# Steps 0 and 1 of an expert loop written out, ranking moved to mid-step, and 16 unread matmuls before the last routing counts

## What was changed

It does eight things.

1. PE: `project_tensor` hands out `unread(n)`, which issues n matmuls of 512 columns that nobody reads. The 20 that there were stay; 16 more stand between step 1's transposes and the counts of the last group. These counts now come ahead of the first `first_part`, and no longer behind it.
2. ACT: the copy `parts` of the last tile's logits (`both_parts`), step 1's `x_hi`, and the exponential of the last group no longer stand behind splits of expert 0's weights.
3. SP: `load(3)` is issued with `load(2)`, ahead of expert 1's weights and of the wait for gates. Steps 0 and 1 are written out; step 1 issues `load(4)`, `store(0)`, `load_gate(4)` and the halves of expert 2, and no plan entry is read for that. Expert 2's w2 is loaded in step 2.
4. DVE and ACT, step 1 written out: `h_lo(0)`, `hidden(1)`, `x_lo(2)`, `h_lo(1)`, `x_lo(3)`, `evict(0)`, then both halves of `lo13` of expert 1; ACT accordingly. No plan is read in it. Before, `h_lo(1)` and `x_lo(3)` were the start of step 2.
5. `lo2` and `hi2` of expert 1 are in step 2.
6. DVE, in steps 2 and 3: `hidden(s)` comes ahead of both halves of a split.
7. The ranking: `later_experts` in step 2, `ranks` in mid-step 4 ahead of `evict`, `slots` at the end of step 4, `records` and `needed` in mid-step 5, `count_pairs` in mid-step 6. PE's `count_later` is at the end of step 3 (before: 1), its matmul for `need` at the start of step 6 (before: 5). POOL scatters the records in steps 5 and 6.
8. `plan_steps` no longer makes a split of its own for step 1: four instructions become two, and the result is one link shorter.

```diff
@@ project_tensor
             pe.wait_ge(s_s, NT - 1)
-            for i in range(20):
-                pe.matmul(ps_m[NT % 2][:, 0:512], y_lo[(NT - 1) % 2][:, 0], wo_lo[:, 0, 0:512], start=True, stop=True)
+            def unread(n):
+                for i in range(n):
+                    pe.matmul(ps_m[NT % 2][:, 0:512], y_lo[(NT - 1) % 2][:, 0], wo_lo[:, 0, 0:512], start=True, stop=True)
+
+            unread(20)
             scores(NT - 2)
...
@@ project_scalar
-            between()
             both_parts(NT - 1)
@@ expert_sync
             def step(s, par, h, left, tiles):
+                if early(s, 1):
+                    load_gate(3, 1, 1, rows[1])
+                    return
                 if left == 3:
                     row = load(s + 3, 1 - par)
+                if early(s, 2):
+                    store(0, 0)
+                    load_gate(4, 0, 2, row)
+                    next_weights(sp, 2, rest=False)
+                    return
+                if early(s, 3):
+                    next_weights(sp, 2, ())
...
-            ahead = load(2, 0)
+            rows = [load(2, 0), load(3, 1)]
             next_weights(sp, 1)
             sp.wait_ge(rt.s_gl, 16 * TOPK * (NT - GROUPED[LAST - 1][0]))
-            load_gate(2, 0, 1, ahead)
+            load_gate(2, 0, 1, rows[0])
@@ expert_tensor
-                if isinstance(s, int) and s == 1:
+                if isinstance(s, int) and s == 3:
                     count_later()
...
-            project_tensor(pe, ahead)
+            unread = project_tensor(pe, ahead)
             turn(1, 1, 0, squares[:, 0])
+            unread(16)
+            rt.counts(pe, LAST, ps_c, squares[:, 1], squares[:, 2])
             pe.wait_ge(ew.s_13hi, 2)
             first_part(0, xt_hi, w13_hi, s_xhi, 1)
-            rt.counts(pe, LAST, ps_c, squares[:, 1], squares[:, 2])
@@ expert_scalar, step
+                if early(s, 2):
+                    h_hi(0)
+                    act.wait_ge(s_hid, 1)
+                    act.activation(sil[:], ps_h[1][:, 0:FE], ACT.Silu).then_inc(s_sil, 1)
+                    x_hi(2, 0)
+                    residual(2, 0, 1)
+                    h_hi(1)
+                    x_hi(3, 1)
+                    residual(3, 1, 1)
+                    ew.hi13(act, 1, second)
+                    act.wait_ge(s_sil, 2)
+                    return
...
+                if early(s, 3):
+                    ew.hi2(act, 1, second)
...
-            project_scalar(act, lambda: x_hi(0, 0), lambda: ew.hi13(act, 0, first, (0,)))
+            project_scalar(act, lambda: x_hi(0, 0))
+            x_hi(1, 1)
+            ew.hi13(act, 0, first, (0,))
+            rt.gate_exp(act, LAST)
             ew.hi13(act, 0, first, (1,))
-            x_hi(1, 1)
-            rt.gate_exp(act, LAST)
@@ expert_vector, step
+                if early(s, 2):
+                    h_lo(0)
+                    hidden(1, 1, 0)
+                    x_lo(2, 0)
+                    h_lo(1)
+                    x_lo(3, 1)
+                    evict(0, 0, 0)
+                    ew.lo13(dve, 1, second)
+                    dve.wait_ge(s_hid, 2)
+                    return
...
-                h_lo(s - 1)
-                if left:
-                    x_lo(s + 1, 1 - par)
+                if not early(s, 3):
+                    h_lo(s - 1)
+                    if left:
+                        x_lo(s + 1, 1 - par)
...
-                with dve.If(split):
-                    ew.lo13(dve, expert + 1, at, (0,))
-                hidden(s, par, h)
-                with dve.If(split):
-                    ew.lo13(dve, expert + 1, at, (1,))
+                if early(s, 4):
+                    hidden(s, par, h)
+                    if s == 2:
+                        ew.lo2(dve, 1, second)
+                    with dve.If(split):
+                        ew.lo13(dve, expert + 1, at)
+                else:
+                    ...
+                if isinstance(s, int) and s == 4:
+                    ranks()
+                if isinstance(s, int) and s == 5:
+                    records()
+                    needed()
+                if isinstance(s, int) and s == 6:
+                    count_pairs()
                 evict(s - 1, 1 - par, h - (1 - par))
                 with dve.If(split):
                     ew.lo2(dve, expert + 1, at)
-                if isinstance(s, int) and s == 1:
+                if isinstance(s, int) and s == 2:
                     later_experts()
-                if isinstance(s, int) and s == 2:
-                    ranks()
-                if isinstance(s, int) and s == 3:
+                if isinstance(s, int) and s == 4:
                     slots()
```

47 lines of the change are left out of this document (24 added, 23 removed).

## The program it belongs to

```
g_idx = argmax(x @ w_router_group)              # one group of 4 for each token
e_logits = (x @ w_router_expert)[group g_idx]   # its 4 experts
top_v, top_i = top_k(e_logits, 2)
top_w = softmax(top_v) * softmax(x @ w_router_group)[g_idx]
h = silu(x @ w1[e]) * (x @ w3[e])               # 1024 -> 256
y = sum over the 2 chosen e of (top_w * h) @ w2[e]   # 256 -> 1024
x = layer_norm(ALPHA * x + y)
```

## The kernel as it stood

| | us |
|---|---|
| median of 3 runs | 1222.95 |
| lowest, highest | 1221.09, 1224.63 |
| profiled execution, its own time | 1221.04 |
| its span in the trace | 1219.3 |
| PE busy | 1130.3 (93%) |
| DVE busy | 808.5 (66%) |
| ACT busy | 538.1 (44%) |
| POOL busy | 186.4 (15%) |

### Profiler output for the unedited kernel

How to read it: one execution, slowest core, us unless ns; L and a number is a source line. 1 busy time by engine, 2 the same in 40 slices (tenths; PEclk the granted TensorE clock), 3 DMA queues, 4 the chain that set the end, 5 groups by cost and what they waited for, 6 DMA issues and landing times.

```text
span 1219.3 us, 20842 instructions
## 1 busy us (share of the span) xinstructions
PE 1130.3 (93%) x5736; PEld 1001.9 (82%) x5737; DVE 808.5 (66%) x1532; ACT 538.1 (44%) x703; POOL 186.4 (15%) x189
## 2 busy tenths in 40 slices
PE   7999999999999999999999987789998999999970
PEld 6999999999999999788888865568887787777750
DVE  4666454474456556667777766776755798888884
ACT  4465343454354445323222215334644676655530
POOL 1000000010001001002223313306001022321222
PEclk9999999999999999999999988899999999999995
DMA  5331598657766444624444228766767789887553
GB/s 185 124 105 54 137 154 113 89 127 132 95 83 233 175 159 146 199 75 139 141 170 160 108 56 280 251 245 210 264 233 245 281 310 367 298 293 283 200 214 138
DMA packets 87277, 221.61 MB, mean 182 GB/s; under 512 B 19152, under 2 KB 45808, under 8 KB 80944
## 3 DMA queue, kind: packets, MB, share of 16 engines
q1 hardware_dynamic: 57824, 129.90, 32.2%
q0 software_dynamic: 18160, 59.53, 14.6%
q10 hardware_dynamic: 11232, 31.47, 13.2%
HBM read 133.75 MB, written 87.11 MB: 181 GB/s over the span
## 4 chain that ended last, share of the span: by engine, by line
PE 70%; DMA 8%; DVE 8%; issue 5%; ACT 2%; DVEq 2%; POOL 1%; ACTq 1%; SPq 1%; POOLq 0%
PE ps_vb_c L292 14%; PE ps_va_b L292 14%; PE ps_h L1469 9%; PE ps_g L292 7%; PE ps_va_b L900 7%; PE ps_vb_c L900 7%; PE ps_o L1447 5%; DMA gate<-g_scr 4%; PE ps_r_i L301 2%; PE ps_x L1436 2%; DVE w_lo_p L1621 1%; DMA x_hi_p<-in_w 1%; PE ps_r_i L913 1%; DMA x_hi_p<-y_scr 1%; ACT x_hi L1110 1%
## 5 line engine op out<-in xcount | busy, mean ns | idle before, releaser
L1469 PE MATMUL ps_h<-x_hi,xt_hi 128*128 x312 | 125.8, 403 | 2.7 <-issue 2.2
L292 PE MATMUL ps_vb_c<-x_hi,w_hi 128*128 (+1 forms) x320 | 115.9, 362 | 9.0 <-DVE x_lo L467 9.0
L1469 PE MATMUL ps_h<-w_lo,xt_hi 128*128 x312 | 122.2, 392 | 0.0
L1469 PE MATMUL ps_h<-x_hi,xt_lo 128*128 x312 | 122.2, 392 | 0.0
L292 PE MATMUL ps_vb_c<-x_hi,w_lo 128*128 (+1 forms) x320 | 115.0, 359 | 0.0
L292 PE MATMUL ps_vb_c<-x_lo,w_hi 128*128 (+1 forms) x320 | 114.2, 357 | 0.0
L292 PE MATMUL ps_va_b<-x_hi,w_lo 128*128 (+1 forms) x320 | 112.7, 352 | 0.0
L292 PE MATMUL ps_va_b<-x_hi,w_hi 128*128 (+1 forms) x320 | 112.6, 352 | 0.0
L292 PE MATMUL ps_va_b<-x_lo,w_hi 128*128 (+1 forms) x320 | 111.8, 349 | 0.0
L1115 DVE TENSOR_TENSOR w_lo<-x_hi_p,x_hi 128x2048 f32 (+1 forms) x32 | 73.1, 2286 | 7.5 <-ACT x_hi L1110 5.9
L482 DVE SCALAR_TENSOR_TENSOR xc<-vb,par,xc 128x416 f32<-128x416 f32 (+1 forms) x60 | 39.1, 651 | 55.4 <-ACT xc L353 51.6
(11 more groups left out here) (360 smaller groups left out, 2663.9 us busy)
## 6 DMA issues: line engine op xcount, KB each, us to landing
x_hi_p<-in_w SPq DMA_DIRECT2D x48, 1024.0 KB, 6.8
o_scr<-x_raw ACTq DMA_DIRECT2D x42, 512.0 KB, 7.6
w_lo_p<-xs_scr SPq DMA_DIRECT2D x41, 512.0 KB, 5.4
o_scr<-w_lo_p SPq DMA_DIRECT2D x41, 512.0 KB, 5.9
w_raw<-in_w_in POOLq DMA_DIRECT2D x19, 512.0 KB, 3.7
xs_scr<-x_raw ACTq DMA_DIRECT2D x18, 512.0 KB, 10.0
x_raw<-in_x_t SPq DMA_DIRECT2D x20, 416.0 KB, 3.3
x_hi_p<-y_scr SPq DMA_DIRECT2D x16, 512.0 KB, 4.3
```

Of the source, the lines that this page charges most:

```text
L292: mm = pe.matmul(ps[i][:, 0:CHUNK], w[:, i, k], x[:, k, bass.ds(c * CHUNK, CHUNK)], start=(k == 0 and n == 0), stop=(k == KT - 1 and n == 2))
L1469: mm = pe.matmul(ps_h[par][:], x[:, par, k], w[:, bass.ds(at, 1), k].rearrange("p o n -> p (o n)"), start=(k == 0 and n == 0), stop=(k == ...
```

## Forecast, written ahead of the run

PE's pace was taken to bound the expert loop, so only its start could gain: 8.1 us there and -0.3 after make 7.8; between that and 8.5 by places, 8.3 was taken: 1222.95 - 8.3 = 1214.6 us, range 1209.5 to 1220.5.

## Timing with the edit

The kernel now needs 0.71% less time.

Changed kernel: 1213.73 us, median of 8 runs (1209.81 to 1216.57); kernel before, on the same chip: 1222.18 us, median of 8 (1220.16 to 1226.06). The ratio is 0.9929, 95% interval 0.9911 to 0.9947. So 8.5 us are gone, where 8.3 were forecast. The profiled execution took 1215.55 us, with a span of 1213.9.

What follows compares the result with a forecast made beforehand.

Steps and rivals of the forecast that it cites:

- a plan's arithmetic past 761: Sign of being wrong at the hand-over: plan arithmetic starting after 761 us, where 759.3 to 760 was expected.
- a tail longer than before: Sign of being wrong: the stretch from output(5) to the end grows, where the loop was forecast unchanged.
- Step 1 (items 3 and 4): Step 1: PE's waits for step 3's rows (1.3 us) and hid (3.3 us) go, plus 2.5 us of low clock.
- The hand-over (items 1, 2 and 8): From routing to plan: earlier logits and a shorter plan gain 0.7 us, bounds -1 and 0.8.
- The cap by the constants: At the plan's arithmetic: it needs consts_sb, landing at 759.33, so it can start at most 0.6 us earlier.
- rival C: Hand-over: scatters share DMA engines with the constants, or the clock stays low; plan 3 us later, 1218.3 us, chance 0.08.
- DVE's queue in steps 2 to 5: Steps 2 to 5: PE waits 1.9, 2.0, none and 0.8 us for DVE; 5.7 us come back at output(3).
- The fall of the clock counted at output(2): Behind PE's 2.0 us wait ahead of output(2): one fall of the clock, costing 1.8 us.
- A: Steps 2 to 5: DVE's queue longer, three more clock falls costing 5.4 us; gain 2.9, 1220.0 us, chance 0.12.
- B: Steps 2 to 4: DVE's queue shorter, no waits in steps 2 and 4, no fall; gain 11.3, 1211.6 us, chance 0.08.
- D: Step 1: hid or step 3's rows still late, held by something else; gain 1 to 2, 1221.5 us, chance 0.07.
- E: Steps 2 to 5: four PE waits of 3.87 us, each with a 1.8 us fall; 7.9 us slower, 1230.8, chance 0.07.

Runs made afterwards that it cites:

- e4: Changed kernel with DVE's and ACT's order in step 1 as before; early load of step 3's rows and new ranking places kept: ratio 0.9955.
- e2: Changed kernel with only the load of step 3's rows put back behind the gates: ratio 0.9941.
- e1: Changed kernel without the 16 unread matmuls: ratio 0.9930.
- e10: Changed kernel without the 16 unread matmuls and with the constants' copy issued from ACT's queue instead of SP's: ratio 0.9872.
- e9b: Changed kernel with later_experts moved to mid-step 4, ranks to step 5, count_later to the end of step 4, need's matmul behind its step's transposes: ratio 0.9890.
- e11: Changed kernel with only DVE's later_experts back in step 1, behind the split of w13: ratio 0.9932.
- e12: e10 and e9b together, on the changed kernel: 1214.78 us against 1232.78 for the kernel before, ratio 0.9856.
- e5: Changed kernel with PE's and ACT's hand-over order as before (items 1 and 2 undone), shorter plan_steps kept: ratio 0.9922.
- e3: Changed kernel with all parts of the ranking at their old places: ratio 1.0004.
- e6: Kernel before, with only the ranking moved to its new places: ratio 0.9957.
- e7: Kernel before, with only step 3's rows loaded early: ratio 0.9991.
- e8: Changed kernel without the 16 unread matmuls, layer norm's copy behind the constants on SP, plan's matmuls ahead of 16 of first_part: ratio 0.9919.

## Review

### Why the prediction was right, point by point

**Total and places.** Forecast 1214.6 with a gain of 8.3; measured 1213.73, 8.5. Output(4) was forecast 8.8 us earlier, and is 9.5 earlier from the mark; on the profile's own clock it is at 821.11, 1.1 us behind the 820.0 forecast, because the routing was 1.9 us later in this run. The closeness of the total is in part luck: against the terms, the stretches missed by -1.8 (output(0)), +0.7 and +2.6 (output(2) and output(3)) and -1.8 us (the tail), and these cancel. Of the 0.9 us between 1214.6 and 1213.73, 0.8 is the kernel before, whose median was 1222.95 of three runs and 1222.18 of eight. Two of the prediction's signs of being wrong are there, read literally: a plan's arithmetic past 761 (761.79, of which the run's later routing is 1.9), and a tail longer than before.

**Step 1 (items 3 and 4)** did as its terms said: 8.4 us in the table against 8.5. Both waits are gone and there is no low clock between 780 and 800. e4 and e2 show the two waits behind it one by one, and correct one thing in the working: 3.3 and 1.3 us are not what each is worth alone. Either edit without the other leaves a wait of 3.0 to 3.2 us.

**The hand-over (items 1, 2 and 8)** is the step that failed: 0.7 us forecast, -1.1 measured. Two things are in it: the plan came 0.5 us earlier where 0.7 was counted, and a fall of the clock ahead of output(0), which the sum put at nothing, cost 1.6. The cap by the constants was the right mechanism for the plan's arithmetic, and it is shown (the 1.46 us of DVE's wait above, e1, e10). But this arithmetic was earlier by 0.04 us only (24.32 against 24.36 from the mark), because SP's issue of the constants came 12.1 us after the mark where it had been 11.3 (749.55 and the earlier trace rows). In the twelve profiles in which SP issues them, this issue lies anywhere between 11.0 and 12.2, with no relation to the edits that I can see. The shorter `plan_steps` gave 0.43 us, not 0.2. Together this is what the copy of the plan shows in DVE's timeline, 29.52 us from the mark before and 29.05 after:

```profile
765.10 0.38 DVE L1740 CAST plan<-ps_cnt 1x236 int32<-1x236 f32 x1
```

```profile
766.52 0.38 DVE L1787 CAST plan<-ps_cnt 1x236 int32<-1x236 f32 x1
```

Behind its copy of the plan DVE splits expert 0's low parts, and PE waits for the first of them ahead of the 16 matmuls of `first_part` that read them. In the kernel before they are this line of PE's timeline:

```profile
769.94 3.95 PE L1498 MATMUL ps_h<-w_lo,xt_hi 128*128 128x512 f32 x16 [1.72 <-DVE w_lo L1115]
```

They start 4.84 us behind the copy in both kernels, so 0.47 us earlier from the mark in the changed one. The wait ahead of them is 2.65 us where it was 1.72 only because PE gets there earlier, and that costs nothing. What costs is the clock, which fell to the low level at 772.3: the 16 matmuls ran in 5.54 us instead of 3.95. That is 0.47 gained and 1.6 lost. The prediction's sign asked only whether the clock falls between 780 and 830, and rival C had it low through the unread matmuls and the 24 behind them, not here.

What made the clock fall is open. It fell in these 16 matmuls in e4, e9b, e11 and e12, and also in e5, which has the old order; it did not in e1, e2, e3 and e10, nor in e6 and e7 with the old one. And single profiles scatter by more than the term: output(0) is at 40.01 to 41.35 in the three kernels with the whole old hand-over (before, e6, e7) and at 40.86 to 43.26 in the six with the whole new one.

**DVE's queue in steps 2 to 5**: right in its places, off in two sizes. The wait ahead of `ps_ht` of step 2 is 0.58 us, not 1.9. I had put a read of the plan of 1.3 us between the split and `hid`; the DVE rows above show no idle time there, since `hid` (790.94) begins as the split ends. So the read must have been made while the split, 4.49 us long, was still running. The same holds for `ht_lo` of step 3 (809.34), directly behind a split of 2.28 us, where the prediction counted a read of 1.3 too. Ahead of `ht_lo` of step 2, behind an instruction of 0.44 us, reads take 1.44 us of idle time, and in e11, where `later_experts` stands in front of `hid`, it is 1.24. The Trainium skill (page "Perfetto Trace Analysis", section "DVE / Act Engine Instruction (TENSOR_ADD, Activation, etc)") says that the sequencer is ready for the next instruction once it has pushed the last one into the wait queue, so that it can run ahead of a long instruction; these rows agree. The wait ahead of output(2), 2.10 us against 2.0 forecast, was right, and the waits ahead of output(3) (none) and output(4) (0.55 against 0.8) too.

**The fall of the clock counted at output(2)**, 1.8 us, did not come: its 12 matmuls take 2.84 us, at the high level. That is the 2.6 us by which the stretch from output(2) to output(3) went better than forecast, together with the small waits left out. It shows the limit of such a term: a wait of 2.10 us had no fall behind it here, 2.65 us from 768.7 on had, and in the experiments the same wait of DVE ahead of output(2) had one in e2 (2.24), e4 (1.88) and e8 (1.79), and none in e1 (1.77), e5 (2.40) and e10 (2.50); and ahead of the 16 matmuls of `first_part` e1 and e10 waited 2.91 us without a fall, where e12 waited the same time and had one (3.92 us for the 16 in e1, 5.55 in PE's timeline of e12):

```profile
777.48 5.55 PE L1508 MATMUL ps_h<-w_lo,xt_hi 128*128 128x512 f32 x16 [2.91 <-DVE w_lo L1118]
```

Length alone does not decide it.

**The tail.** Forecast as unchanged; it was 1.8 us longer. The loop there holds the same instructions. What differs is the clock, in windows of the kernel after:

```profile
915.00:930.00 15.00, 10.95 (x42) 8.66 (x41) 9.72 (x8) 8.61 (x8) 1.87 (x1) 0.77 0.56 205
1010.00:1020.00 10.00, 8.14 (x35) 6.71 (x34) 9.61 (x10) 7.41 (x9) 4.10 (x3) 0.83 0.66 240
```

and of the kernel before:

```profile
925.00:940.00 15.00, 12.62 (x54) 10.45 (x55) 11.96 (x11) 6.97 (x8) 1.91 (x1) 0.89 0.72 251
1010.00:1020.00 10.00, 9.96 (x52) 8.22 (x50) 8.73 (x10) 9.28 (x11) 2.42 (x3) 1.00 0.90 341
```

6.8 us more of low clock, at half speed, are up to 3.4 us. The same spell near 190 us from the mark lasts 3.4 us in some runs and 6.8 in others, of the same part of the program, and the second one (1010 to 1020) is in no other of the fourteen profiles. So I take the 1.8 us for scatter between runs and not for a cost of the change; it isn't shown.

**The rivals.** A (more falls) did not come between 780 and 830. B (a shorter queue and no fall) came in two of its three terms, the missing fall and 0.58 for 1.9 us; what it would have added was lost in the hand-over and the tail. C (a later plan by shared DMA engines) did not come: the constants took 12.2 us to land (12.5 before), though the scatters started 1.6 us earlier from the mark. (What the prediction quotes from the Trainium skill, page "DMA: Bandwidth & Descriptors", that an engine takes turns between queues, stands in its section "Queues, rings and completion order" and not in "Terms". The rows show no delay by it, but they test it little: the scatters began only 1.9 us before the constants had landed.) D is excluded by the rows at 781.43 and 781.65. E needed waits of 1.9 us on the mean; they were 0.58, 2.10, 0 and 0.55. How near it was, e3 shows: with the ranking at its old places PE waited 6.30 and 4.94 us, and the kernel was no faster than before.

### What to carry to other kernels

A wait that is taken away is worth what the next one leaves. Here the early `hid` and the early rows alone gave nothing until DVE's book-keeping was moved away from the same steps (e3), and that move alone gave about half (e6). So add up the queue of the engine that is asked next, step by step, and spread its optional work over steps without a split. And before filling an idle PE to keep its clock up, look at what ends the stretch: here the landing of a transfer of 428 KB, which shared full DMA engines and stood behind the weights in its queue, set the start of the plan, and 16 unread matmuls neither cost nor brought anything that the ratios show.

### What the runs showed of the hardware

- A read of the plan on DVE costs 1.24 to 1.74 us of idle time behind a short instruction (1.24 in e11, 1.44 in the changed kernel, 1.27 to 1.74 in the earlier trace rows), and none behind splits of 4.49 and 2.28 us.
- POOL's issue of an indirect transfer lasts 0.96 us, but 7.00 us when DVE's splits (two SBUF operands each) run beside it from 766.83 to 773.5; before it was 7.26. It ends at 774.25, 0.7 us behind the last of the splits. In nine of the fourteen profiles an issue runs into these splits, and it lasts 6.95 to 7.59 us in each; in the other five (e1, e3, e8, e9b, e10) the last issue ends at most 0.1 us into the splits, and none lasts over 1 us. Spans on POOL are rough in these profiles.
- The constants' copy (428 KB) needed 12.2 to 15.1 us from issue to landing behind the weights in SP's queue (twelve kernels), and 9.4 and 10.1 us in ACT's queue (e12, e10).
- The granted clock, 1.2 GHz in the low spells and 2.4 GHz otherwise, fell behind a wait of 1.79 us ahead of output(2) in one kernel and did not behind 2.50 us at the same place in another.
